# Moving four pieces of ScalarE and VectorE work around the first experts of a one-core MoE encoder

### Which function is being tuned?

```python
def hierarchical_moe(h, w_coarse, b_coarse, w_fine, b_fine, w_gate, w_up, w_down):
    coarse = h @ w_coarse + b_coarse                 # 4 groups
    p_coarse = softmax(coarse); grp = argmax(coarse)
    fine_g = (h @ w_fine + b_fine)[group grp]        # 4 experts of that group
    top_v, top_i = top_k(fine_g, 2)
    w_top = softmax(top_v) * p_coarse[grp]
    comb = one_hot(grp * 4 + top_i) * w_top          # weight of each expert for each token
    g = einsum('sd,edf->sef', h, w_gate)
    u = einsum('sd,edf->sef', h, w_up)
    a = silu(g) * u * comb
    return einsum('sef,efd->sd', a, w_down)
x = x + hierarchical_moe(rms_norm(x, norm_ffn), ...)
out = rms_norm(x, final_norm)
```

### Which lines change?

Two orders change, one on each engine; no operation is added or taken away.

- VectorE: the lo part of unit 1 is made before the two xt_lo pieces of expert 0, and `weights(2, 2)` after them; before, it was the other way round.
- ScalarE: the cast of unit 2 goes ahead of expert 0's xt_hi; the cast of unit 3 comes behind expert 1's xt_hi and ahead of the tanh of expert 0. Before, unit 2 stood between the two xt_hi, and unit 3 behind the tanh. The cast of unit 4 stays behind the tanh, now first there.

```diff
--- before.py
+++ after.py
@@ -914,7 +914,6 @@
                 act.copy(v(at_hi, 0, [1, 256]), pv(6, 0, [1, 256])).then_inc(sem("at_hi"), 1)
             if not peeled or e < 15:
                 if peeled and e == 0:
-                    unit_hi(2, 2, 1, 2)
                     act.dma_start(v(gfin, 0, [1, D]), a["final_norm"].partition_broadcast(P)).then_inc(sem("gf_in"), 16)
                 xt_take(e + 1, 1 - odd)
                 if not peeled or e >= 1:
@@ -923,6 +922,8 @@
                     y_take(1, True, 0)
             elif e == 15:
                 unit_hi(47, 47 % EU, load_of(47, 0), 2)
+            if peeled and e == 0:
+                unit_hi(3, 3, 1, 0)
             if not peeled or e < 16:
                 act.wait_ge(sem("e_used"), 2 if peeled and e == 0 else 3 * e + 1)
                 if not peeled or e >= 1:
@@ -930,7 +931,8 @@
                 act.activation(v(act_t, 0, [1, FF]), pv(1 if odd else 0, 0, [1, FF]), ACT.Tanh,
                                scale=0.5).then_inc(sem("tanh"), 1)
             if not peeled or e < 15:
-                unit_hi(3 * e + 3, (n0 + 1) % EU, load_of(n0 + 1, i), 0)
+                if not peeled or e >= 1:
+                    unit_hi(3 * e + 3, (n0 + 1) % EU, load_of(n0 + 1, i), 0)
                 unit_hi(3 * e + 4, (n0 + 2) % EU, load_of(n0 + 2, i), 1)
             if peeled and e == 16:
                 for j in range(2):
@@ -944,6 +946,7 @@
                     y_first()
                 y_take(e, odd, 3 * i + (e0 - 1) // 2)
 
+        unit_hi(2, 2, 1, 2)
         xt_take(0, 0)
         for e in range(3):
             step(e)
@@ -1557,7 +1560,7 @@
         dve.wait_ge(sem("e_hi_done"), 1)
         first_lo(0)
         first_lo(1).then_inc(sem("e_lo_done"), 1)
-        weights(2, 2)
+        unit_lo(1, 1, 1)
 
 
         def step(e0, i=None):
@@ -1598,7 +1601,7 @@
                                                  SUB).then_inc(sem("y_lo"), 1)
 
         xt_rest(0, 0)
-        unit_lo(1, 1, 1)
+        weights(2, 2)
         for e in range(3):
             step(e)
         with dve.Fori(0, 2) as i:
```

### Where does the old version spend its time?

How to read it: one execution, slowest core, us unless ns; L and a number is a source line. 1 busy time by engine, 2 the same in 40 slices (tenths; PEclk the granted TensorE clock), 3 DMA queues, 4 the chain that set the end, 5 groups by cost and what they waited for, 6 DMA issues and landing times.

```text
span 620.5 us, 9153 instructions
## 1 busy us (share of the span) xinstructions
PE 592.2 (95%) x3210; PEld 474.2 (76%) x3210; DVE 421.4 (68%) x790; ACT 324.6 (52%) x539; POOL 212.4 (34%) x234
## 2 busy tenths in 40 slices
PE   6999999999999999999999999999799999999992
PEld 4888788879777767777777888887477788888871
DVE  4898314992487573554842379438789899999967
ACT  5864342231354434454253327234468899899863
POOL 3609987993000900000000000022643974751210
PEclk8999999999999999999999999999999999999997
DMA  9997424210452222122322335974599999999745
GB/s 305 158 243 189 111 69 137 80 57 1 122 151 68 69 77 77 53 69 68 102 69 68 100 91 138 306 287 168 161 350 410 383 379 384 391 380 384 253 108 179
DMA packets 89377, 111.62 MB, mean 180 GB/s; under 512 B 19629, under 2 KB 66895, under 8 KB 89336
## 3 DMA queue, kind: packets, MB, share of 16 engines
q1 hardware_dynamic: 79088, 93.61, 46.5%
q0 software_dynamic: 7280, 15.25, 9.4%
q10 hardware_dynamic: 2968, 2.22, 1.3%
HBM read 102.08 MB, written 14.75 MB: 188 GB/s over the span
## 4 chain that ended last, share of the span: by engine, by line
PE 78%; DVE 8%; DMA 4%; SPq 4%; ACT 3%; issue 2%; DVEq 0%; ACTq 0%
PE bank L1654 21%; PE bank L1656 21%; PE bank L1655 20%; DMA raw<-in_w_mem_kv 3%; PE bank L1836 2%; PE bank L1810 2%; PE bank L1823 2%; PE bank L2046 2%; DVE e_lo L1538 2%; PE bank L1771 1%; SPq L461 1%; DMA xf<-acc_scratch 1%; PE bank L1775 1%; PE bank L1956 1%; ACT e_hi L818 1%
## 5 line engine op out<-in xcount | busy, mean ns | idle before, releaser
L1016 DVE TENSOR_TENSOR w_lo<-raw,w_hi 128x1024 fp32r<-128x1024 f32 x55 | 74.0, 1346 | 105.0 <-ACT w_hi L567 104.5
L1654 PE MATMUL bank<-h_hi,w_hi 128*128 128x512 f32 x320 | 128.2, 401 | 0.2 <-DVE w_lo L1016 0.2
L1656 PE MATMUL bank<-h_hi,w_lo 128*128 128x512 f32 x320 | 124.9, 390 | 0.0
L1655 PE MATMUL bank<-h_lo,w_hi 128*128 128x512 f32 x320 | 124.6, 389 | 0.0
L1538 DVE TENSOR_TENSOR e_lo<-eraw,e_hi 128x2048 fp32r<-128x2048 f32 x47 | 106.9, 2301 | 5.4 <-ACT e_hi L818 5.2
L818 ACT CAST e_hi<-eraw 128x2048 fp32r<-128x2048 f32 x48 | 92.0, 1918 | 7.4 <-PE bank L1656 7.4
L567 ACT CAST w_hi<-raw 128x1024 fp32r<-128x1024 f32 x55 | 57.5, 1046 | 33.9 <-PE bank L1656 33.6
L1656 PEld LDWEIGHTS bank<-h_hi,w_lo 128*128 128x128 f32 x320 | 60.0, 188 | 13.0
L1654 PEld LDWEIGHTS bank<-h_hi,w_hi 128*128 128x128 f32 x320 | 60.2, 188 | 12.4 <-issue 0.7
L1655 PEld LDWEIGHTS bank<-h_lo,w_hi 128*128 128x128 f32 x320 | 60.2, 188 | 11.4
L2288 POOL TENSOR_TENSOR wcf<-wcf,prt 128x160 f32<-128x160 f32 x1 | 0.5, 457 | 195.5 <-DMA wcf<-in_moe_w_fine 195.5
(11 more groups left out here) (407 smaller groups left out, 1238.8 us busy)
## 6 DMA issues: line engine op xcount, KB each, us to landing
raw<-in_w_in SPq DMA_DIRECT2D x40, 512.0 KB, 3.8
eraw<-in_moe_w_gate SPq DMA_DIRECT2D x32, 512.0 KB, 12.0
eraw<-in_moe_w_up SPq DMA_DIRECT2D x32, 512.0 KB, 17.3
eraw<-in_moe_w_down SPq DMA_DIRECT2D x32, 512.0 KB, 12.9
raw<-in_w_out SPq DMA_DIRECT2D x8, 512.0 KB, 3.8
x_sb<-in_x SPq DMA_DIRECT2D x4, 512.0 KB, 5.2
raw<-in_w_mem_kv SPq DMA_DIRECT2D x4, 512.0 KB, 15.8
raw<-in_w_br_na SPq DMA_DIRECT2D x4, 512.0 KB, 3.4
```

Of the source, the lines that this page charges most:

```text
L1016: dve.tensor_tensor(v(l_, o, [1, 1024]), v(raw, 1024 * (c % RAW), [1, 1024]), raw32(v(h_, o, [1, 1024])), SUB).then_inc(sem("w_lo_done"), 1)
L1654: pe.matmul(dst, w[0], x[0], start=first, stop=False)
L1655: pe.matmul(dst, w[0], x[1], start=False, stop=False)
L1656: return pe.matmul(dst, w[1], x[0], start=False, stop=last)
```

### What were the times without the change?

| what | value |
|---|---|
| time, median of 3 (all three) | 623.71 us (623.18, 623.71, 624.05) |
| span of the profiled execution | 620.5 us |
| mean granted TensorE clock | 0.990 |
| busy PE / DVE / ACT / POOL over the span | 95% / 68% / 52% / 34% |
| 444 to 448.3 us (first rows gathered): PE, DVE, ACT busy | 1.62, 2.20, 1.39 of 4.30 us |
| 455 to 460 us (expert 0 to 1): PE, DVE, ACT busy | 4.24, 3.67, 5.00 of 5.00 us |
| 500 to 540 us (experts in the loop): PE, DVE, ACT, POOL busy | 40.00, 39.03, 36.08, 25.81 of 40.00 us |
| idle time of VectorE before xt_lo, until ACT's xt_hi | 2.0 us, once |

### Did it help?

The kernel needs nearly the same time, 0.25% more.

The changed kernel takes 625.55 us (median of 22 runs, 622.40 to 628.04) against 623.69 us for the kernel before (22 runs, 622.56 to 626.43) timed beside it: ratio 1.0025, 95% interval 1.0015 to 1.0036. That is +1.6 us by the ratio, +1.9 us by the medians. Timed a second time it took 626.97 us against 624.10 us, ratio 1.0045, 1.0025 to 1.0065.

What follows compares the result with a forecast made beforehand. VectorE's lo parts and the gathered rows were taken to bound the first experts; expert 4's rows starting 0.7 to 2.7 us later, less some of a 0.3 us wait, gave likeliest +1.4 us: 625.1 us, range 622.8 to 626.8.

Steps and rivals of the forecast that it cites:

- a shift in the first experts reaches the end nearly whole: TensorE is busy the whole time between 500 and 540 us, so earlier shifts carry through to the end.
- 0.77 us of TensorE's waiting would go, and no more: Unit 3's lo part ends about 0.9 us sooner, removing TensorE's 0.77 us wait at 459.52; the only gain found.
- the early lo part fits into VectorE's idle time and unit 2's cast delays nothing: Before the first xt_lo, VectorE idles 2.00 us, a unit's lo part takes about 2.24 us; ScalarE idles 5.7 us.
- the weights come some 4 us later: The second half's routing weights on VectorE come near 449.6 us, some 4 us later; that half's scatters wait for them.
- the last scatter is issued at 456.5 to 458.5 and not at 454.39: On GpSimd, late weights and stretched indirect issues together move the last scatter's issue from 454.39 to 456.5 to 458.5.
- the lists are read back 2 to 4 us later and the gather of expert 4 is issued at 471 to 473: Later scatters delay the read-back 2 to 4 us, moving expert 4's gather issue from 468.95 to 471 to 473.
- the gather of expert 4 needs 8.8 us to land, as before: Expert 4's rows needed 8.8 us to land, at 477.8; they were forecast to land at 479.8 to 481.8.
- the step begins 0.7 to 2.7 us later: TensorE's turning of expert 4's rows, at 479.08 before, starts 0.7 to 2.7 us later because rows land late.
- a later wait of 0.3 us absorbs a little: A wait of 0.3 us after the step on expert 4's rows takes up a little of its delay.
- The sum: Whole kernel: +0.4 to +2.4 us, likeliest +1.4; chances: faster 0.13, within 0.2% 0.41, slower 0.46.
- GpSimd's indirect issues stretch while VectorE subtracts from SBUF to SBUF: GpSimd's indirect issues go from about 1.0 to 2.6 us, ending about 1 us after the running lo part.

### Why was the prediction right, and where its steps missed?

The change moved four pieces of work. The main cause of the measured loss is one of them: the routing weights of the second half of the tokens, about 0.8 us of VectorE work that TensorE never reads, went from before the first xt_lo to behind it. The scatters of the token lists wait for them, the read-back of the lists waits for the scatters, the gather of expert 4 waits for the read-back, and TensorE then waited 3.25 us (2.70 us in a second trace of the changed kernel) for expert 4's rows. In the first trace of the changed kernel everything from the first gather on lies 1.37 us later than in that of before, for reasons outside the change; the second trace has no such offset. Putting only these weights back took the kernel to 623.19 us (ratio to before 0.9992); moving only them in the kernel before took that to 627.09 us (1.0062); keeping them late but fetching expert 4's rows from a list that exists early took 623.80 us (0.9995), where the changed kernel beside it took 626.97 us (1.0045).

- That a shift in the first experts reaches the end nearly whole: right. In the first trace of after TensorE starts the transposes of expert 5 at 494.52 and not 489.01 us, 5.5 us later, and the span is 5.2 us longer. From there to the end almost nothing is given back. In the second trace expert 5's transposes start 3.9 us later and the span is 4.4 us longer.
- That 0.77 us of TensorE's waiting would go, and no more: right in the trace, where the wait before expert 1's second half is gone. Counted from the start of expert 1's transposes, unit 3's lo part begins 5.1 us later in the changed kernel and 6.05 us later in before, so 1.0 us sooner where about 0.9 was forecast. The gain belongs to ScalarE's half: the kernel with that half alone has lost the same wait. It could not be seen in the time (0.9998, interval 0.9987 to 1.0009), so how much of it reaches the end is open; in the traces without the wait TensorE's clock was at 1.2 GHz at the start of the experts, which took back about as much (0.9 us with ScalarE's half alone).
- That the early lo part fits into VectorE's idle time and unit 2's cast delays nothing: right. The idle time before the first xt_lo fell from 2.00 to 0.55 us in the first trace and to none in the second, and in the first trace xt_lo still waited for ScalarE's xt_hi, which waited for TensorE's transposes.
- That the weights come some 4 us later: right. Counted from the first gather of each trace, the last of their instructions comes 3.9 us later in before and 8.4 us later in after.
- That the last scatter is issued at 456.5 to 458.5 and not at 454.39: right. It is at 457.02 in the second trace of after, and at 458.76 less the offset of 1.37, so 457.4, in the first.
- That the lists are read back 2 to 4 us later and the gather of expert 4 is issued at 471 to 473: this is the step that was most mis-sized. The read-back starts at 465.79 in the second trace, 5.0 us later than the 460.80 of before, and at 467.21 less 1.37, also 5.0 us later, in the first; the gather is issued at 475.03 and 474.4. The prediction moved the last scatter by 2 to 4 us and the read-back by the same, so it left the scatter's time to landing at the old value. From issue to the start of the read-back it was 6.4 us before, 8.8 us in the second trace of after, where the issue itself took only 0.97 us, and 8.5 us in the first. From the read-back to the issue of the gather it was 8.15 us before and 9.2 and 8.5 us after: in the second trace the small copy of GpSimd in front of the gather took 2.09 us, where it had taken 0.21. Why the scatter lands more slowly was not isolated. Its lateness alone is not the reason: with the weights put back it was issued at 454.61, 0.2 us later than before, and still took 8.0 us.
- That the gather of expert 4 needs 8.8 us to land, as before: too much. It took 7.7 us in the first trace and 7.1 in the second, which by luck hid part of the missing time in front of it. The rows landed at 482.0 (offset taken off) and 482.1 us, where 479.8 to 481.8 was forecast.
- That the step begins 0.7 to 2.7 us later: too little for the profiled executions. The rows landed about 4.3 us later than the 477.8 us of before, the slack of 1.3 us at their reader went, and the transposes of expert 4 start 3.2 us later in the second trace (482.27 against 479.08 us) and 4.4 us later in the first, or 3.1 us with the offset taken off.
- That a later wait of 0.3 us absorbs a little: right. The wait of 0.32 us at 485.93 is gone, and where the clock stayed up behind the wait for the rows, 9.4 us passed from expert 4's transposes to expert 5's, against 9.9 us before.
- The clock was missing from the sum: it can fall in the wait or behind it. The 12 matmuls behind expert 4's transposes took 4.4 us in the first trace of after (484.43 to 488.85), with the clock at 1.2 GHz up to 488 us, and 2.8 us at 2.4 GHz in the kernel with the early rows (481.46 to 484.30): 1.6 us. From expert 4's transposes to expert 5's the two traces of the changed kernel took 11.0 and 10.7 us, 1.6 and 1.3 us more than the 9.4 us of the two other traces with this wait (the kernel before with only the weights late, and the weights moved yet one unit later), in which the clock stayed up. So this is a cost of some executions. The Trainium skill, "TensorE: Matmul & The Clock Gate", section "What's actually happening", says that a gate sets the array's clock to one of these levels by how busy the array has been. The traces agree in direction, since each fall came with a wait: in the second trace during it, in the first about 1.5 us after TensorE had started again.
- The sum: predicted +1.4 us, measured +1.6 by the ratio (0.9 to 2.3) and, the second time, +2.8 (1.6 to 4.1). It came close although the delay of the rows was too small and the clock was at nothing, and that is in part luck and not fully explained. One part is that the first profile of after is of an execution near the top of its kernel's times (627.82 us) and that of before of one near the bottom: its span is 620.5 us, and times lie 2.1 us above spans in after's runs, so that by an estimate from those runs it took about 622.6 us, the low end of its 22 runs. Two single executions overstate the difference. Another is the clock at the start of the experts, which stayed at 2.4 GHz only in the trace of before. From the first transposes to expert 1's that trace took 4.97 us and the seven others 5.7 to 6.9 us. If most executions of the kernel before lose the clock there too, TensorE comes about 1 us later to expert 4's rows in them, and the changed kernel's step is about 2 us and not 3.1; this is an estimate from these rows, and no second trace of the kernel before exists. Whether the wait is shorter in the typical execution of the changed kernel was not seen, since the two profiles show one execution each.

That GpSimd's indirect issues stretch while VectorE subtracts from SBUF to SBUF held in every trace. With a lo part running from 451.30 to 453.59, the scatter issued at 452.20 took 2.30 us and ended 0.9 us behind it; the gather of expert 2, issued at 446.39 during the early lo part (446.26 to 448.55), took 3.03 us and ended 0.9 us behind that; the same instructions take 0.97 to 1.08 us when no lo part runs at their issue. The Trainium skill, "SBUF — State Buffer", section "SBUF: two separate sides", says that VectorE with two SBUF inputs and a GpSimd operation that reads SBUF share one pair of ports, and that the later one is blocked until the first is through. The traces agree where the lo part came first. Where the issue came first they do not: two lo parts that started at 457.50 us, while a scatter issued at 457.02 ran to 457.99, took the usual 4.49 us. The stretched issues alone are not the loss: with the weights put back to their old place the first late scatter also took 1.91 us, and no wait came of it.

### What carries over to other kernels?

Before filling an engine's idle gap, follow what the displaced instructions release on other engines, not only what they cost where they stand: 0.8 us of small arithmetic fed a chain of three dependent transfers (scatter, read-back, gather) that ended 32 us later at a TensorE with hardly any idle time behind it. Between such a chain's end and its reader there is a slack that can be read from the trace (here the rows landed at 477.8 us and were turned at 479.08), and in these traces a delay beyond it was paid in full at the reader (about 4.3 us of delay, 3.1 to 3.2 us of step), sometimes with the clock on top. If such a chain is moved, re-size each transfer's time to landing too, since it is not a constant: here one scatter took 6.4 to 8.8 us and one gather 7.1 to 9.1 us.

### What did the runs show of the hardware that was not expected?

- The last scatter of the token lists took 6.4 us from issue to the start of the read-back in before, and 8.8 us where it was issued 2.6 us later, with its issue as short (0.97 us both times); but also 8.0 us where it was issued only 0.2 us later, with the weights put back.
- Waits of TensorE of nearly the same length had different effects on the clock: with 3.25 and 2.70 us it fell to 1.2 GHz, with 2.83 and 3.32 us it stayed at 2.4 GHz.
- The clock also fell at the start of the experts, somewhere between 445 and 453 us, in seven of the eight traces, in or behind a wait of 2.0 to 3.2 us for the first rows; in the trace of before, with 2.38 us, it did not. The kernel before with only the weights late gives TensorE the same instructions and its clock fell too, so this is no effect shown to be the change's. It is one reason why two single traces differ by more than the medians.
